# A hybrid decoder step: first tiles in halves and by kind, sample convolution behind the gating, fp32r statistics

**Trace summary.** How to read it: one execution, slowest core, us unless ns; L and a number is a source line. 1 busy time by engine, 2 the same in 40 slices (tenths; PEclk the granted TensorE clock), 3 DMA queues, 4 the chain that set the end, 5 groups by cost and what they waited for, 6 DMA issues and landing times.

```text
span 1184.9 us, 22030 instructions
## 1 busy us (share of the span) xinstructions
PE 1171.3 (99%) x8736; PEld 1167.8 (99%) x8736; DVE 762.2 (64%) x1164; ACT 487.7 (41%) x591; POOL 13.0 (1%) x45
## 2 busy tenths in 40 slices
PE   9999999999999999999999999999999999999996
PEld 9999999999999999999999999999999999999996
DVE  6999889986775555644646457455464464645655
ACT  7534433345644333334333333333333334333345
POOL 0000000000000000000000000000000000000003
PEclk9999999999999999999999999999999999999998
DMA  9565545554555555555555555555555555555552
GB/s 338 161 199 172 161 130 178 161 160 161 159 174 149 177 163 172 162 159 166 167 162 160 164 170 161 153 173 167 161 161 158 176 160 162 163 170 159 162 156 82
DMA packets 105384, 197.04 MB, mean 166 GB/s; under 512 B 7936, under 2 KB 11136, under 8 KB 105344
## 3 DMA queue, kind: packets, MB, share of 16 engines
q1 hardware_dynamic: 102928, 195.24, 53.6%
q10 hardware_dynamic: 2416, 1.25, 0.4%
HBM read 192.97 MB, written 3.49 MB: 166 GB/s over the span
## 4 chain that ended last, share of the span: by engine, by line
PE 94%; DVE 1%; issue 0%; ACT 0%; DVEq 0%; ACTq 0%
PE bank L1129 31%; PE bank L1131 31%; PE bank L1130 31%; DVE x_sb L1081 0%; PE bank L1109 0%; PE bank L1203 0%; PE bank L1184 0%; PE bank L1204 0%; PE bank L1115 0%; DVE wl L628 0%; ACT work L600 0%; PE bank L1242 0%; DVEq L146 0%; PE bank L1246 0%; PE bank L1244 0%
## 5 line engine op out<-in xcount | busy, mean ns | idle before, releaser
L628 DVE TENSOR_TENSOR wl<-raw,wh 128x1024 fp32r<-128x1024 f32 x359 | 436.9, 1222 | 363.9 <-ACT wh L423 363.7
L423 ACT ACTIVATE wh<-raw 128x1024 fp32r<-128x1024 f32 x359 | 380.3, 1061 | 650.0 <-PE bank L1131 644.8
L1129 PE MATMUL bank<-xh_sb,wh 128*128 128x288 f32 x1912 | 568.2, 297 | 1.4 <-DVE g_sb L796 1.0
L1130 PE MATMUL bank<-xl_sb,wh 128*128 128x288 f32 x1912 | 564.0, 295 | 0.0
L1131 PE MATMUL bank<-xh_sb,wl 128*128 128x288 f32 x1912 | 562.1, 294 | 0.0
L1129 PEld LDWEIGHTS bank<-xh_sb,wh 128*128 128x128 f32 x1912 | 358.3, 187 | 2.4 <-DVE g_sb L796 1.2
L1131 PEld LDWEIGHTS bank<-xh_sb,wl 128*128 128x128 f32 x1912 | 359.9, 188 | 0.0
L1130 PEld LDWEIGHTS bank<-xl_sb,wh 128*128 128x128 f32 x1912 | 358.8, 188 | 0.4
L1129 PE MATMUL bank<-mh_sb,wh 128*128 128x288 f32 x960 | 285.0, 297 | 0.0
L1130 PE MATMUL bank<-ml_sb,wh 128*128 128x288 f32 x960 | 283.2, 295 | 0.0
L1131 PE MATMUL bank<-mh_sb,wl 128*128 128x288 f32 x960 | 282.2, 294 | 0.0
(11 more groups left out here) (154 smaller groups left out, 292.2 us busy)
## 6 DMA issues: line engine op xcount, KB each, us to landing
raw<-in_w_gate SPq DMA_DIRECT2D x88, 512.0 KB, 3.7
raw<-in_w_up SPq DMA_DIRECT2D x88, 512.0 KB, 3.7
raw<-in_w_down SPq DMA_DIRECT2D x88, 512.0 KB, 3.8
raw<-in_w_in SPq DMA_DIRECT2D x63, 512.0 KB, 3.9
raw<-in_w_out SPq DMA_DIRECT2D x32, 512.0 KB, 3.9
x_sb<-in_x SPq DMA_DIRECT2D x8, 288.0 KB, 6.7
out_y<-x_sb SPq DMA_DIRECT2D x6, 288.0 KB, 2.4
out_a<-g_sb ACTq DMA_DIRECT2D x1, 604.0 KB, 6.7
```

Of the source, the lines that this page charges most:

```text
L423: act.activation(slot(wh, t), slot(raw, t), ACT.Copy).then_inc(hi_ready, 1)
L628: dve.tensor_tensor(slot(wl, t), slot(raw, t), slot(wh, t).bitcast(F32), ALU.subtract).then_inc(lo_ready, 1)
L1129: pe.matmul(banks[n][:, 0:T], W_H[:, k, cols], hi_, start=(first and k == 0), stop=False)
L1130: pe.matmul(banks[n][:, 0:T], W_H[:, k, cols], lo_, start=False, stop=False)
```

**Old kernel.**

- time, median of 3: 1187.3 us (1186.74 to 1188.93)
- profiled execution, time: 1186.91 us
- its span: 1184.9 us
- TensorE matmul busy: 1171.3 us, 99%
- VectorE busy: 762.2 us, 64%
- ScalarE busy: 487.7 us, 41%
- VectorE busy from 60 to 100 us: 39.86 of 40 us
- VectorE busy from 100 to 200, 200 to 300 us: 88.01, 81.80 us
- mean granted TensorE clock: 0.997 of full

**Task.**

```python
xn = rmsnorm(x, norm_mix_g)
proj = jnp.einsum('bld,de->ble', xn, w_in)                 # 2048 -> 8 x 512
a_val, a_gate, p, c_h, c_b, c_c, d_u, d_v = jnp.split(proj, 8, axis=-1)
glu = a_val * jax.nn.sigmoid(a_gate)
ya, nbuf_a = causal_dwconv(buf_a, glu, conv_a_w)           # depthwise, width 31
ya = jax.nn.silu(layernorm(ya + conv_a_b, ln_a_g, ln_a_b))
pooled, nbuf_p = causal_multiscale_pool(buf_p, p, pos)     # windows 2, 4, 8, 16
yb = (per-group linear map of pooled) * pool_scale
yc = c_b * causal_dwconv(buf_c, c_c * c_h, sconv_w)        # width 3
vn = layernorm(d_v, sgu_ln_g, sgu_ln_b)
yd = d_u * chunk_spatial_mix(vn, sgu_w, sgu_b)
mix = rmsnorm(stack([ya, yb, yc, yd]), out_norm_g)         # each mixer by itself
x = x + mix @ w_out
x = x + (silu(xn2 @ w_gate) * (xn2 @ w_up)) @ w_down       # d_ff = 5632
y = rmsnorm(x, final_norm_g)
```

**Change tried.** It does these things. The first loads of `x` and of tiles 0 and 1 are split in halves, and only the first 16 columns of `vec` are loaded at the start; the rest, the histories and the matrices follow at tiles 8 to 11. Tiles 0 to 5 are multiplied by kind: all hi x hi of a half or a tile, then all hi x lo, then all lo x hi. Nine warming matmuls instead of ten wait for one constant instead of five. The sample convolution moves from tiles 8 to 12 to tiles 17 to 20, covers all 31 taps there (`sample_lags` is gone), and its taps lie side by side in `vec`. The statistics' input is split into two fp32r parts by two new VectorE operations in `fold`, and each statistic is two fp32r matmuls. `STEPS` is laid out anew, and several statistics come one or two tiles later. Two buffers for the last sums are taken from `vt`.

```diff
-STEPS = {16: 5, 18: 5, 19: 5, 20: 5, 21: 5, 22: 5, 25: 1, 26: 1, 28: 4, 29: 5, 30: 4, 32: 1, 33: 2, 34: 1, 35: 1,
-         36: 2, 38: 1, 40: 2, 41: 1, 42: 5, 43: 5, 44: 5, 45: 3, 46: 5, 48: 4, 49: 1, 50: 5, 51: 1, 53: 4, 54: 1, 59: 1,
-         60: 5, 61: 5, 62: 5, 64: 4, 65: 1, 66: 5, 69: 3}
+STEPS = {16: 5, 21: 5, 22: 5, 25: 2, 26: 2, 27: 2, 28: 4, 29: 5, 30: 5, 32: 2, 33: 1, 34: 2, 35: 2,
+         36: 4, 38: 2, 40: 2, 41: 2, 42: 5, 43: 5, 44: 5, 45: 3, 46: 5, 47: 2, 48: 5, 49: 2, 50: 5, 51: 2, 53: 3, 54: 2,
+         55: 1, 56: 1, 57: 1, 58: 1, 59: 2, 60: 5, 61: 4, 62: 4, 64: 3, 65: 1, 66: 3, 69: 2}
-ROOT_AT = {10: "s1", 35: "b_rms", 38: "d_var", 51: "d_rms", 67: "c_rms", 75: "a_var", 82: "a_rms", T_G0 + 4: "s2"}
+ROOT_AT = {10: "s1", 35: "b_rms", 39: "d_var", 52: "d_rms", 67: "c_rms", 77: "a_var", 84: "a_rms", T_G0 + 5: "s2"}
...
+            sp.dma_start(X[:, 0:1, :], a["x"][:, 0:1, :]).then_inc(x0_landed, 16)
+            load_half(0, 0, first_landed[0])
+            sp.dma_start(X[:, 1:2, :], a["x"][:, 1:2, :]).then_inc(x_landed[0], 16)
+            load_half(0, 1, raw_landed[0])
...
-            act.dma_start(vec[:, :], a["vec"]).then_inc(vec_landed, 16)
+            act.dma_start(vec[:, 0:KD], a["vec"][:, 0:KD]).then_inc(vec_landed, 16)
...
+            act.wait_ge(x0_landed, 16)
+            x_block(0)
+            hi_half(0, 0)
+            act.wait_ge(x_landed[0], 16)
+            x_block(1)
+            hi_half(0, 1)
+            x_part(1)
+            hi_half(1, 0)
+            hi_half(1, 1)
+            for q in range(HALF_TILES, AHEAD):
                 x_part(q)
                 hi_at(q)
...
             def fold(dst, src, i):
...
                 dve.tensor_tensor(dst[:, 0, :], dst[:, 0, :], dst[:, 1, :], ALU.add).then_inc(quartered, 1)
+                dve.wait_ge(quartered, i)
+                if i > 1:
+                    dve.wait_ge(misc_full, MISC_AT[STATS[i - 2]] + 1)
+                dve.tensor_copy(stat_h[:, :], dst[:, 0, :]).then_inc(stat_hi, 1)
+                dve.wait_ge(stat_hi, i)
+                dve.tensor_tensor(stat_l[:, :], dst[:, 0, :], stat_h[:, :].bitcast(F32), ALU.subtract).then_inc(stat_lo, 1)
...
-                if t == 8:
-                    dve.wait_ge(hist_landed, 48)
-                    sample_products(0)
-                    sample_products(1)
...
-                if t in (9, 11):
-                    sample_sum(t // 2 - 4)
-                    sample_products(t // 2 - 2)
-                if t == 12:
-                    sample_sum(2)
-                    sample_sum(3)
...
                 if t == 17:
-                    sample_lags()
+                    dve.wait_ge(banks_free, use_of(1, NG - 1) + 1)
+                    sample_products(0)
+                    sample_products(1)
+                if t in (18, 19):
+                    sample_sum(t - 18)
+                    sample_products(t - 16)
+                if t == 20:
+                    sample_sum(2)
+                    sample_sum(3)
...
-            def mean_of(name, ready, src):
+            def mean_of(name, weights=mean_g):
 
                 M = into(name)
-                pe.wait_ge(*ready)
-                pe.matmul(M[:, 0:T], ones_g[:, :], src, start=True, stop=True).then_inc(misc_full, 1)
+                pe.wait_ge(stat_lo, STATS.index(name) + 1)
+                pe.matmul(M[:, 0:T], weights[:, :], stat_h[:, :], start=True, stop=False)
+                pe.matmul(M[:, 0:T], weights[:, :], stat_l[:, :], start=False, stop=True).then_inc(misc_full, 1)
...
+            def by_kind(t, ks, hi_made, lo_made):
+
+                W_H, W_L = (slot(x, t).rearrange("p (k n) -> p k n", k=TK) for x in (wh, wl))
+                last_x = t * TK + ks[-1] + 1
+                pe.wait_ge(x_hi, last_x)
+                pe.wait_ge(*hi_made)
+                for k in ks:
+                    for n in range(NG):
+                        pe.matmul(bank[n][:, 0:T], W_H[:, k, n * P:(n + 1) * P], XH[:, t * TK + k, :], start=(t == 0 and k == 0), stop=False)
+                pe.wait_ge(x_lo, last_x)
...
+                pe.wait_ge(*lo_made)
...
+            for t in range(HALF_TILES):
+                by_kind(t, (0,), (first_hi, t + 1), (first_lo, t + 1))
+                by_kind(t, (1,), (hi_ready, t + 1), (lo_ready, t + 1)).then_inc(tile_used, 1)
+            for t in range(HALF_TILES, EARLY):
+                by_kind(t, range(TK), (hi_ready, t + 1), (lo_ready, t + 1)).then_inc(tile_used, 1)
```

More of the change, by code:

```diff
@@ L47 @@
 AHEAD = RING - 1
+HALF_TILES, EARLY = 2, 6
 GA, GS = CW - 1 + SEQ, CW - 1 + NS
@@ L184, in hybrid_step @@
         s2_bc = sb("s2_bc", T)
-        sum_sq, one_sq = sb("sum_sq", T), sb("one_sq", T)
-        ident, ones, ones_d, ones_g = (sb(n, P) for n in ("ident", "ones", "ones_d", "ones_g"))
+        sum_sq, one_sq = vt_sb[:, 0:T], vt_sb[:, T:2 * T]
+        stat_h, stat_l = sb("stat_h", T, F32R), sb("stat_l", T, F32R)
+        ident, ones_d = (sb(n, P) for n in ("ident", "ones_d"))
+        mean_d, mean_g = (sb(n, P, F32R) for n in ("mean_d", "mean_g"))
         vec = sb("vec", NV)
@@ L201, in tap @@
         def tap(k, b):
-            return v("conv_a_w", k * NG + b)
+            return v("conv_a_w", b * CW + k)
         def halves(buf, b, width, first, at, n):
@@ L261, in hybrid_step @@
             "vec_landed", "sgu_landed", "mats_landed", "hist_landed", "corner_landed"))
-        first_landed, first_hi, first_lo = (sem(n) for n in ("first_landed", "first_hi", "first_lo"))
+        first_landed = [sem(f"first_landed{t}") for t in range(HALF_TILES)]
+        first_hi, first_lo, x0_landed = sem("first_hi"), sem("first_lo"), sem("x0_landed")
         hi_ready, lo_ready, tile_used = sem("hi_ready"), sem("lo_ready"), sem("tile_used")
@@ L278, in hybrid_step @@
         mix_hi, mix_lo = [sem(f"mix_hi{m}") for m in range(4)], [sem(f"mix_lo{m}") for m in range(4)]
-        conv_s_prod, conv_s_sum, conv_s_bias, conv_s_done = (sem(n) for n in (
-            "conv_s_prod", "conv_s_sum", "conv_s_bias", "conv_s_done"))
+        conv_s_prod, conv_s_sum, conv_s_bias = (sem(n) for n in ("conv_s_prod", "conv_s_sum", "conv_s_bias"))
         z_biased, x_added, x2_squares, x2_added = (sem(n) for n in ("z_biased", "x_added", "x2_squares", "x2_added"))
@@ L344, in load, with load_half @@
                 sp.dma_start(slot(raw, t).rearrange("p (k n) -> p k n", k=TK), src).then_inc(raw_landed[landed_in], 16)
-            for t in range(T_LOOP):
+            def load_half(t, k, landed):
+                half = slot(raw, t)[:, k * GRP:(k + 1) * GRP]
+                sp.dma_start(half, tile_source(t)[:, k, :]).then_inc(landed, 16)
+            sp.dma_start(X[:, 0:1, :], a["x"][:, 0:1, :]).then_inc(x0_landed, 16)
+            load_half(0, 0, first_landed[0])
+            sp.dma_start(X[:, 1:2, :], a["x"][:, 1:2, :]).then_inc(x_landed[0], 16)
+            load_half(0, 1, raw_landed[0])
+            for t in range(1, T_LOOP):
                 if t < XQ:
@@ L349, in _ @@
                     sp.dma_start(X[:, bs, :], a["x"][:, bs, :]).then_inc(x_landed[t], 16)
-                if t == 0:
-                    for k, landed in ((0, first_landed), (1, raw_landed[0])):
-                        sp.dma_start(raw[:, k * GRP:(k + 1) * GRP], tile_source(0)[:, k, :]).then_inc(landed, 16)
+                if t < HALF_TILES:
+                    load_half(t, 0, first_landed[t])
+                    load_half(t, 1, raw_landed[t])
                 else:
@@ L355, in _ @@
                 if t == XQ:
-                    sp.dma_start(WT, a["sgu_wt"]).then_inc(sgu_landed, 16)
+                    sp.dma_start(vec[:, KD:], a["vec"][:, KD:]).then_inc(hist_landed, 16)
+                if t == XQ + 1:
                     for buf, width, name in ((G, GA, "hist_a"), (PP, PA, "hist_p"), (C, CA, "hist_c")):
                         sp.dma_start(buf[:, :, width:], a[name]).then_inc(hist_landed, 16)
+                if t == XQ + 2:
+                    sp.dma_start(WT, a["sgu_wt"]).then_inc(sgu_landed, 16)
+                if t == XQ + 3:
                     sp.dma_start(PWV, a["pool_w"].rearrange("g c d -> c g d")).then_inc(mats_landed, 16)
@@ L446, in table, with x_block @@
             def table(func):
[L448 to L453, removed]
+                act.activation(scrap[:, :], ones_d[:, 0:1], func)
+            def x_block(b):
+                act.activation(XH[:, b, :], X[:, b, :], ACT.Copy, scale=v("norm_mix_g", b)).then_inc(x_hi, 1)
             def x_part(q):
@@ L456, in x_part, with hi_half @@
                 for b in range(q * TK, (q + 1) * TK):
[L457 to L464, removed]
+                    x_block(b)
+            def hi_half(t, k):
+                act.wait_ge(*((first_landed[t], 16) if k == 0 else (raw_landed[t], 16)))
+                half = slice(k * GRP, (k + 1) * GRP)
+                act.activation(slot(wh, t)[:, half], slot(raw, t)[:, half], ACT.Copy).then_inc(first_hi if k == 0 else hi_ready, 1)
+            act.wait_ge(const_ready, 1)
```

(135 more changed lines are left out.)

21 lines of the change are left out of this document (11 added, 10 removed).

**Predicted.** TensorE, busy 99% of the span, was taken to bound the kernel. Four terms (0.9, 0.55, 1.1, 2.1 us) gave 4.7 us, less 0.5 set aside: 1187.3 - 4.2 = 1183.1 us, range 1181.2 to 1186.0 us.

**After the run.** The edit hardly moved the run time (-0.45%).

| | before | after |
|---|---|---|
| time, median of 5 | 1187.64 us (1186.74 to 1188.93) | 1182.39 us (1182.00 to 1182.75) |
| ratio to before | | 0.9955, 95% interval 0.9944 to 0.9965 |
| profiled execution, time | 1186.91 us | 1182.56 us |
| its span | 1184.9 us | 1180.6 us |
| TensorE matmul busy | 1171.3 us | 1169.0 us |

The kernel became 5.25 us faster (0.45%). The two profiled executions differ by only 4.3 us: the one of before was among its fastest (1186.91 us; 24 later runs of the same kernel lie between 1187.03 and 1189.06 us, median 1187.78 us), 0.7 us under the median of 1187.64.

The account below looks back on a forecast made before the run.

Parts of the forecast that it names:

- The statistics: Each of ten statistics costs TensorE 0.48 us; two fp32r products cost 0.27, so ten save 2.1 us.
- The start: First product starts at 5.7 us instead of 6.61, since the first half tile lands near 5.1 us: 0.9 us.
- its 0.55 us: Tile 1 starts at 10.63 us instead of 10.08, for want of its remainder; halves and by kind remove that wait.
- The gating: At 62 us TensorE waits 0.98 us for VectorE, late through the sample convolution; moving that behind the gating saves 1.1 us.
- Taps side by side: If these don't shorten the sample convolution's products, the drain at tile 23 comes late; no separate size given.
- The 0.5 us set aside for VectorE after 62 us: VectorE is nearly full from 62 to 200 us; 0.5 us subtracted for possible late drain and little pooling slack.
- The strongest way to a time above: VectorE falls behind at strip ends, tiles 23 to 63; TensorE waits about 1 us at four or five: 1187.5 us.

**Why the forecast held, and which of its steps missed.**

The main cause of the 5.25 us: TensorE waited less between the start and the gating near 60 us (VectorE's multiplying of the first two strips, which frees banks for TensorE), about 3.3 us, and ten statistics became cheaper, about 1.9 us. The second part is read from traces: between two fixed marks, the pooling products near 100 us and the last sums, 1071.05 us became 1069.36 us with nine of the ten statistics in between; with fp32 statistics put back alone that stretch took 1071.06 us again, and the kernel 1184.91 us instead of 1182.39. The first part is the rest of 5.25 us, and it is one joint term, not two. The two traces show 2.45 us of it (the pooling products came at 99.48 instead of 102.12 us, less one statistic); the profiled execution of before was 0.7 us faster than its kernel's median, and this is most of the difference.

**The sum.** 1183.1 us was forecast, 4.2 us less than 1187.3; measured was 5.25 us less than 1187.64. The direction and the range held; the sizes of single terms did not all. Start and gating together were put at 2.55 us and gave 3.3, the statistics at 2.1 and gave 1.9, and 0.5 us were set aside for a delay that did not come.

**The statistics: right.** 2.1 us were forecast from the spacing of products around one statistic (0.48 us against 0.27). Measured: 0.19 us each between the marks, 1.9 us in ten. Two fp32r products at 0.133 us are the 0.27. The Trainium skill (FP8 and Floating Point Precision, "TensorE Precision Notes") says that true fp32 takes four passes through the array. An estimate by that page, four passes of 288 columns at 2.4 GHz and one column a cycle, is 0.48 us, and the trace agrees with its 0.48 us.

**The start: mis-sized, and its limit missed.** The forecast had the first product at 5.7 us instead of 6.61, since it took the first half tile to land near 5.1 us whatever the loads' size. That half was rounded from 4.17 us on, and the first product came at 4.95 us. That extra advance counted for nothing: with two more warming matmuls the first product came at 5.72 us and the kernel took 1182.37 us, the same. What holds tile 2 back is its weights, which were free to be rounded only at 11.64 us; TensorE took it up at 12.84 us with 0.27 us of waiting. Tile 6 started 1.09 us earlier in the two traces compared, where 1.45 us had been forecast. But the old start varies: in three executions with it `x` for tile 1 was rounded from 6.95, 7.36 and 8.48 us on, and TensorE waited 0.4, 0.8 and 1.7 us for that tile. The forecast read its 0.55 us from the most fortunate of the three. With the old start put back alone in the kernel after, the time was 1183.95 us (on a chip where the kernel before took 1187.59), so the start is worth 1.6 us there. In the three traces with the old start tile 6 came at 26.73, 27.14 and 28.28 us; in five executions with the new start it came between 25.38 and 25.99 us. How much of these steadier starts comes from the halves and how much from the smaller constants was not tried.

**The gating: right in kind, wrong in being added by itself.** The forecast took 0.9 + 0.55 us from the start and 1.1 us from the wait of 0.98 us at the gating as if each came alone. In the kernel before, VectorE was 19.79 of 20 us busy before the gating, so TensorE's arrival did not matter there: with the new start alone the kernel took 1188.56 us against 1187.78, no gain, and the pooling products came at 103.73 instead of 102.12 us. With the taps side by side alone it took 1186.06 us, and TensorE's wait at the gating was gone, in an execution whose tile 1 was late. With everything new but the sample convolution put back before the gating it took 1183.56 us, 1.2 us more than the change, with a wait of 0.79 us there. So the start pays only once VectorE is early enough, and for the new start both the cheap products and the move are needed. The forecast did not ask whether VectorE would still be on time for a TensorE that comes earlier. That its plain sum came near is partly luck: the change made the new start, the cheap products and the move together, and VectorE came to the gating at 56.31 us instead of 61.45.

**A part that neither the forecast nor a run singles out.** In the kernel before, VectorE's way to the gating began 1.69 us late, since ScalarE could round a tile only at 29.56 us, after 1.79 us of waiting for a DMA; from there VectorE had hardly a pause. With the new start alone that rounding came at 31.14 us, and the gating later by the same 1.6 us. In the kernel after it came at 28.98 us, without a wait for a DMA. The change also spreads the loads of histories and matrices from tile 8 over tiles 9 to 11. This may have helped VectorE to be early; it was not put back by itself, so how the gain at the gating divides among the cheap products, the move and the spread loads stays open. For the same reason the run with the new start alone, with all these loads and the constants at tile 8, does not show what this start would have given with the loads spread.

**Taps side by side: the forecast left this open.** It is what shortened each sample product from 1.99 to 1.19 us. The Trainium skill (SBUF — State Buffer, "Door 1: The DMA port swizzle") says that consecutive accesses to one 16-byte line run at full bandwidth and that each access to a new line pays a penalty; the old taps lay four fp32 elements, so one such line, apart. The trace agrees, with 0.80 us more for 992 elements at the old distance.

**The 0.5 us set aside for VectorE after 62 us: not needed.** It is busy 39.74 of 40 us to 100 us and 94.49 of 100 us after that, but TensorE has no wait behind it between the gating and the last sums. The strongest way to a time above, TensorE waiting at several strip ends, did not occur. Whether it would have without the cheaper sample products, which save 3.2 us of VectorE's time in this stretch, was not tried.

**What to carry to other kernels.**

Before adding up gains that lie ahead of the same meeting point of two engines, ask which of them arrives last there: here the new start gave nothing while VectorE was full (1188.56 us against 1187.78) and 1.6 us once VectorE had slack (1183.95 against 1182.39). A wait at a start that comes from a DMA's landing has to be read from several executions, not from one. Small operands that are read many times with a stride are worth laying side by side: here that took 40% off each product that read them.

**What the runs showed of the hardware.**

In two traces TensorE went on at about half its pace for one to two microseconds while the granted clock of the records stood at full. The granted clock stands at 1.00 (2.4 GHz) in every microsecond from 1 us on, yet with nine warming matmuls from 1.07 us the first eight products of the kernel after take 2.05 us (0.26 us each) and from 7.00 us on they come 0.13 to 0.14 us apart. With the new start alone on the kernel before, the first four take 1.10 us (0.27 us each), from 5.19 us, at the same record of the clock. With eleven warming matmuls the first eight products take 1.14 us, from 5.72 us, and with the statistics put back to fp32, whose start is that of the kernel after, they take 1.13 us from 4.87 us. So the same start has reached the full pace by 4.87 us in one execution and only at 7.00 us in another. Windows of 1 us of TensorE, after (us, length, busy and matmuls, granted clock, DMA share, GB/s):
```profile
4.00:5.00 1.00, 1.00 (x7) 1.00 0.91 226
5.00:6.00 1.00, 1.00 (x6) 1.00 0.89 243
6.00:7.00 1.00, 1.00 (x6) 1.00 1.07 322
7.00:8.00 1.00, 1.00 (x9) 1.00 0.93 337
```
And the first twelve products with the statistics in fp32 (start us, us):
```profile
4.87 0.77 PE L1185 MATMUL bank<-xh_sb,wh 128*128 128x288 f32 x4
...
5.48 0.69 PE L1189 MATMUL bank<-xl_sb,wh 128*128 128x288 f32 x4
...
6.00 0.69 PE L1193 MATMUL bank<-xh_sb,wl 128*128 128x288 f32 x4
```
The slow products cost nothing here, as tile 2 waited for its weights all the same: it came at 12.84 us after them, and at 12.58 us with eleven warming matmuls, both times right behind its rounding.
